# Attention: divide finished pairs of heads by their sums instead of every block of probabilities, and turn and mask the even mixer's probabilities in halves of 64 rows

**Trace summary.** The page is one execution under the profiler, slowest core; times in us unless marked ns, Lnnn a source line. Parts: engine busy times, 40 slices in busy tenths (PEclk is TensorE's granted clock), DMA queues, the critical chain, the costliest instruction groups (busy, mean ns, idle before and its releaser), DMA issues.

```text
span 3389.6 us, 47920 instructions
## 1 busy us (share of the span) xinstructions
PE 3334.5 (98%) x18368; PEld 2740.6 (81%) x18368; DVE 2094.2 (62%) x2991; ACT 1541.7 (45%) x2418; POOL 2007.8 (59%) x2336
## 2 busy tenths in 40 slices
PE   9999999999999999999999999999999999999999
PEld 8888868888888888758888886788788877888887
DVE  5556776644764477876645678326766685238667
ACT  4334554333533355575333547434444566334444
POOL 6555655555655557754665558555655676546664
PEclk9999999999999999999999999999999999999999
DMA  5223303233232412202332220123222210332321
GB/s 175 81 86 120 104 26 120 80 112 112 81 106 87 136 61 94 84 2 85 125 112 100 81 87 23 61 90 125 100 100 87 92 60 14 98 114 88 111 100 62
DMA packets 89267, 303.42 MB, mean 90 GB/s; under 512 B 10448, under 2 KB 15056, under 8 KB 88656
## 3 DMA queue, kind: packets, MB, share of 16 engines
q1 hardware_dynamic: 86928, 298.27, 26.0%
q10 hardware_dynamic: 2112, 2.10, 0.2%
HBM read 296.13 MB, written 2.10 MB: 88 GB/s over the span
## 4 chain that ended last, share of the span: by engine, by line
PE 44%; DVE 10%; issue 2%; POOL 1%; ACT 1%; DMA 0%; DVEq 0%; ACTq 0%; POOLq 0%
PE bank L426 8%; PE bank L427 8%; PE bank L428 8%; PE bank L983 3%; PE bank L985 3%; PE bank L984 3%; PE bank L1324 1%; DVE red L1347 1%; PE scores L1270 1%; PE bank L2437 1%; PE bank L1289 1%; PE bank L2438 1%; PE bank L2439 1%; POOL extra_lo L415 1%; DVE sqsum L584 1%
## 5 line engine op out<-in xcount | busy, mean ns | idle before, releaser
L415 POOL TENSOR_TENSOR w_lo<-w_raw,w_hi 128x256 fp32r<-128x256 f32 x1754 | 1380.2, 822 | 1048.8 <-ACT w_hi L388 798.4
L426 PE MATMUL bank<-xh,w_hi 128*128 128x512 f32 x2544 | 994.2, 391 | 4.1 <-issue 1.5
L428 PE MATMUL bank<-xh,w_lo 128*128 128x512 f32 x2544 | 988.6, 389 | 0.0
L427 PE MATMUL bank<-xl,w_hi 128*128 128x512 f32 x2544 | 988.4, 389 | 0.0
L388 ACT ACTIVATE w_hi<-w_raw 128x1024 fp32r<-128x1024 f32 (+2 forms) x485 | 498.9, 1039 | 672.4 <-DMA w_raw<-in_ffn_up 272.1
L426 PEld LDWEIGHTS bank<-xh,w_hi 128*128 128x128 f32 x2544 | 477.8, 188 | 103.8 <-issue 3.2
L428 PEld LDWEIGHTS bank<-xh,w_lo 128*128 128x128 f32 x2544 | 477.6, 188 | 99.8
L427 PEld LDWEIGHTS bank<-xl,w_hi 128*128 128x128 f32 x2544 | 477.9, 188 | 96.7 <-issue 0.5
L1106 DVE TENSOR_TENSOR y_tok<-y_tok,bank 128x512 f32<-128x512 f32 x232 | 157.5, 685 | 224.0 <-PE bank L985 224.0
L415 POOL TENSOR_TENSOR extra_lo<-extra_raw,w_hi 128x256 fp32r<-128x256 f32 x208 | 187.1, 932 | 138.9 <-ACT w_hi L388 119.4
L1140 DVE TENSOR_TENSOR work<-bank,sqsum 128x512 f32<-128x512 f32 x88 | 60.7, 690 | 268.1 <-PE bank L428 268.1
(11 more groups left out here) (460 smaller groups left out, 6170.9 us busy)
## 6 DMA issues: line engine op xcount, KB each, us to landing
w_raw<-in_ffn_up SPq DMA_DIRECT2D x176, 512.0 KB, 3.5
w_raw<-in_b_ffn_up SPq DMA_DIRECT2D x64, 512.0 KB, 3.6
extra_raw<-in_ffn_down SPq DMA_DIRECT2D x52, 512.0 KB, 4.5
w_raw<-in_b_gates SPq DMA_DIRECT2D x48, 512.0 KB, 3.5
extra_raw<-in_b_ffn_down SPq DMA_DIRECT2D x40, 512.0 KB, 4.6
w_raw<-in_od_in SPq DMA_DIRECT2D x33, 512.0 KB, 3.6
w_raw<-in_b_in SPq DMA_DIRECT2D x24, 512.0 KB, 3.8
w_raw<-in_ffn_down SPq DMA_DIRECT2D x20, 512.0 KB, 3.5
```

Of the source, the lines that this page charges most:

```text
L415: ins = pool.tensor_tensor(lo_of(g, part), raw_of(g, part), hi_of(g, part).bitcast(F32), ALU.subtract)
L426: pe.matmul(out, wh, hi, start=first, stop=False)
L427: pe.matmul(out, wh, lo, start=False, stop=False)
L428: return pe.matmul(out, wl, hi, start=False, stop=last)
```

**Old kernel.**

| what | value |
|---|---|
| median of 3 runs | 3391.56 us (3388.77 to 3391.95) |
| the profiled execution | 3391.45 us, span 3389.6 us |
| mean granted TensorE clock | 0.998 |
| busy TensorE / VectorE / ScalarE / GpSimd | 98% / 62% / 45% / 59% |
| GpSimd, product of probabilities and inverted sums | 88 times, 151.3 us busy |
| where attention runs, from the span's start | about 429 to 500, 2043 to 2150 and 2763 to 2863 us |

**Computes.**

```python
def windowed_gqa(q, k, v, sink):                       # even mixer
    ...
    s = jnp.where(valid[None, :, None, None], s, -jnp.inf)
    m = jnp.maximum(jnp.max(s, axis=-1, keepdims=True), sk)
    p = jnp.exp(s - m)
    denom = jnp.sum(p, axis=-1, keepdims=True) + jnp.exp(sk - m)
    o = jnp.einsum('bnhgqk,bnkhd->bnqhgd', (p / denom).astype(v.dtype), vw)

def blocked_attention(q, k, v, scale):                 # second block, twice a layer
    def one_block(qblk):
        sc = jnp.einsum('bqhgd,bkhd->bhgqk', qblk, k).astype(jnp.float32) * scale
        p = jax.nn.softmax(sc, axis=-1).astype(v.dtype)
        return jnp.einsum('bhgqk,bkhd->bqhgd', p, v)
```

**Modification.** Probabilities are no longer divided by their sums. VectorE writes each unit's inverted sums into a tile, SyncE sends the inverted sums of a finished pair of heads to DRAM as rows of 512 tokens (elements of 4 bytes) and reads each row back onto 64 partitions, and VectorE multiplies the finished pair's output by them as it leaves PSUM; ScalarE then rounds it, and GpSimd takes the rest (VectorE for the last pair). The even mixer now turns its probabilities as the second block does, as two transposes of 64 rows each, and adds each mask in four matmuls of 64 rows instead of two of 128.

```diff
@@ attend_pe
-                    for side in range(2):
-                        for at, mask in u["masks"]:
-                            mm = pe.matmul(scores[g % 2][:, side, at:at + P], e_ident[:], e_mask[:, mask, :], start=False,
-                                           stop=True, skip_group_check=True)
+                    for at, mask in u["masks"]:
+                        for h in range(2):
+                            for side, rows in enumerate((slice(0, HD), slice(HD, P))):
+                                mm = pe.matmul(scores[g % 2][:, side, at:at + P], e_ident[rows, h, :], e_mask[rows, mask, h, :],
+                                               start=False, stop=h == 1, skip_group_check=True)
...
-                    pe.wait_ge(probs_scaled, g + 1)
-                    if u["rows"]:
...
-                    for side, (done, free) in () if u["rows"] else enumerate(((turned_a, copied_a), (turned_b, copied_b))):
-                        if g:
-                            pe.wait_ge(free, g)
+                    pe.wait_ge(probs_ready, g + 1)
+                    if g:
+                        pe.wait_ge(copied_a, g)
+                        pe.wait_ge(copied_b, g)
+                    for side in range(2):
                         for j in range(u["keys"] // P):
-                            mm = pe.transpose(bank[TURNED + side][:, j * P:(j + 1) * P],
-                                              pbuf[:, g % 4, side, j * P:(j + 1) * P], ident[:])
-                        mm.then_inc(done, 1)
+                            for t, rows in enumerate((slice(0, HD), slice(HD, P))):
+                                at = (side * (u["keys"] // P) + j) * HD
+                                mm = pe.transpose(bank[TURNED + t][:, at:at + HD], pbuf[rows, g % 4, side, j * P:(j + 1) * P],
+                                                  ident[rows, rows])
+                                if (side, j) == (1, u["keys"] // P - 1):
+                                    mm.then_inc(turned_b if t else turned_a, 1)
@@ attend_dve
-                    if g >= 4:
-                        dve.wait_ge(probs_scaled, g - 3)
...
-                    dve.reciprocal(r[:, 8:10], r[:, 4:6]).then_inc(sums_inverted, 1)
+                    dve.reciprocal(inverse[:, hd % 2, :, u["n"]], r[:, 4:6]).then_inc(sums_inverted, 1)
...
-                    dve.wait_ge(head_rounded, hd + 1)
-                    dve.tensor_tensor(u["lo"], bank[HEADS[hd % 2]][:], u["hi"].bitcast(F32), ALU.subtract)\
-                       .then_inc(head_split, 1)
+                    dve.wait_ge(attended, c.units + e + 1)
+                    dve.wait_ge(inverse_spread[hd % 2], 32 * (hd // 2 + 1))
+                    dve.tensor_tensor(u["raw"], bank[HEADS[hd % 2]][:], u["norm"], ALU.mult).then_inc(head_normed, 1)
@@ attend_pool
-                pool.wait_ge(sums_inverted, g + 1)
-                p = pbuf[:, g % 4, :, 0:u["keys"]]
-                pool.tensor_tensor(p, p, red[:, g % 4, 8:10].unsqueeze(2).broadcast_to([P, 2, u["keys"]]), ALU.mult)\
-                    .then_inc(probs_scaled, 1)
+                    pool.wait_ge(head_rounded, hd + 1)
+                    pool.tensor_tensor(u["lo"], u["raw"], u["hi"].bitcast(F32), ALU.subtract).then_inc(head_split, 1)
@@ new: attend_sp, for the last unit of each pair
+                sp.wait_ge(sums_inverted, c.units + s + 1)
...
+                sp.dma_start(inverse_rows[h].rearrange("s (n q) -> q s n", q=P), inverse[:, h], allow_slow_non_contiguous=True)\
+                  .then_inc(inverse_stored[h], 16)
+                sp.wait_ge(inverse_stored[h], 16 * nth)
+                if hd:
+                    sp.wait_ge(head_normed, hd - u["apart"])
...
+                for side in range(2):
+                    sp.dma_start(u["norm"][side * HD:(side + 1) * HD, :], inverse_rows[h, side:side + 1, :].to_broadcast([HD, S]))\
+                      .then_inc(inverse_spread[h], 16)
```

More of the change, by code:

```diff
@@ L206, in build @@
         sb("fill", [P, 48])
+        inverse = sb("inverse", [P, 2, 2, 4])
+        norm_a = sb("norm_a", [P, S])
+        inverse_rows = nc.dram_tensor("inverse_rows", (2, 2, S), F32, kind="Internal").ap()
         sqsum = sb("sqsum", [P, S])
@@ L221, in build @@
         BF16 = mybir.dt.bfloat16
+        even_fixed = [("e_tab", [P, 2560], F32), ("e_wg", [P, 2, P], F32), ("e_small", [P, 14], F32),
+                      ("e_nsink", [P, 6, 2], F32), ("e_mask", [P, 2, 2, P], BF16), ("e_ident", [P, 2, P], BF16), ("e_fill", [P, 64], BF16),
+                      ("e_pw", [P, 2, S], F32), ("e_u", [P, 2, S + 16], F32), ("e_a", [P, 2, S + 16], F32),
+                      ("e_qk", [P, 8, S], F32), ("e_v", [P, 2, S], F32)]
         e_tab, e_wg, e_small, e_nsink, e_mask, e_ident, _, e_pw, e_u, e_a, e_qk, e_v, m_hi, m_lo = over(
[L223 to L227, removed]
+            "hh", *even_fixed, ("m_hi", [P, KD, S], F32R), ("m_lo", [P, KD, S], F32R))
+        m_raw = over("hh", *[(n + "_", s, d) for n, s, d in even_fixed], ("m_gap", [P, KD, S], F32), ("m_raw", [P, KD, S], F32))[-1]
         odd_fixed = [("o_tab", [P, 2 + 2 * P], F32), ("o_small", [P, 234], F32), ("o_a", [32, 2], F32),
@@ L260, in build @@
             ("mm_hi", [P, KD, S], F32R), ("mm_lo", [P, KD, S], F32R))[2:]
+        ya_raw, _, _, yb_raw = over(
+            "hh", *[(n + "___", s, d) for n, s, d in tab2], ("ya_gap", [P, 4, S], F32), ("ya_raw", [P, 4, S], F32),
+            ("bt_gap", [P, 2, S], F32), ("yb_gap", [P, 4, S], F32), ("yb_raw", [P, 4, S], F32))[3:]
         c_raw = over("hh", *[(n + "__", s, d) for n, s, d in tab2 + head2 + mid2], ("c_raw", [P, QR + KR, S], F32))[-1]
@@ L300, in build @@
         scores_ready, rowmax_ready, probs_ready = sem("scores_ready"), sem("rowmax_ready"), sem("probs_ready")
-        sums_inverted, probs_scaled = sem("sums_inverted"), sem("probs_scaled")
+        sums_inverted, head_normed = sem("sums_inverted"), sem("head_normed")
+        inverse_stored, inverse_spread = ([sem(f"{n}{i}") for i in range(2)] for n in ("inverse_stored", "inverse_spread"))
         turned_a, turned_b, copied_a, copied_b = sem("turned_a"), sem("turned_b"), sem("copied_a"), sem("copied_b")
@@ L1279, in attend_pe @@
                     u, g = units[s - BEHIND], c.units + s - BEHIND
-                    pe.wait_ge(probs_scaled, g + 1)
-                    if u["rows"]:
-                        if g:
[L1283 to L1292, removed]
-                    for side, (done, free) in () if u["rows"] else enumerate(((turned_a, copied_a), (turned_b, copied_b))):
-                        if g:
-                            pe.wait_ge(free, g)
-                        for j in range(u["keys"] // P):
-                            mm = pe.transpose(bank[TURNED + side][:, j * P:(j + 1) * P],
-                                              pbuf[:, g % 4, side, j * P:(j + 1) * P], ident[:])
-                        mm.then_inc(done, 1)
+                    pe.wait_ge(probs_ready, g + 1)
[3 more added lines that the diff above has]
+                    for side in range(2):
+                        for j in range(u["keys"] // P):
+                            for t, rows in enumerate((slice(0, HD), slice(HD, P))):
[4 more added lines that the diff above has]
+                                    mm.then_inc(turned_b if t else turned_a, 1)
                 if s < n and units[s]["joint"]:
@@ L1317, in attend_pe @@
                     if u["n"] == 0 and hd >= 2:
-                        pe.wait_ge(head_split, hd - 1)
+                        pe.wait_ge(head_normed, hd - 1)
                     if s - BEHIND - 1 in ready:
@@ L1329, in turned_part @@
         def turned_part(turned, g, u, t):
[L1331 to L1334, removed]
+            return (turned[g % 2][:, :, 0:u["keys"]].rearrange("p a (j t q) -> p a j t q", t=2, q=HD)[:, :, :, t, :],
+                    bank[TURNED + t][:, 0:u["keys"]].rearrange("p (a j q) -> p a j q", a=2, q=HD))
         def attend_dve(dve, ch, c, units, turned, early=()):
@@ L1362, in attend_dve @@
                         ch.link(dve.tensor_tensor(r[:, 4:6], r[:, 4:6], r[:, 6:8], ALU.add))
-                    dve.reciprocal(r[:, 8:10], r[:, 4:6]).then_inc(sums_inverted, 1)
+                    hd = c.heads + u["head"]
+                    if u["n"] == 0 and hd >= 2:
+                        dve.wait_ge(inverse_stored[hd % 2], 16 * (hd // 2))
+                    dve.reciprocal(inverse[:, hd % 2, :, u["n"]], r[:, 4:6]).then_inc(sums_inverted, 1)
                 if 0 <= s - BEHIND < n:
@@ L1372, in attend_dve @@
                     u, hd = units[e], c.heads + units[e]["head"]
-                    dve.wait_ge(head_rounded, hd + 1)
-                    dve.tensor_tensor(u["lo"], bank[HEADS[hd % 2]][:], u["hi"].bitcast(F32), ALU.subtract)\
-                       .then_inc(head_split, 1)
+                    dve.wait_ge(attended, c.units + e + 1)
+                    dve.wait_ge(inverse_spread[hd % 2], 32 * (hd // 2 + 1))
```

(81 more changed lines are left out.)

**Predicted.** The prediction took TensorE to bound attention nearly everywhere, with short waits. From 3391.6 us it took 8 for the second block and 4 for the even mixer, the trip hidden: 3379.5 us, range 3368 to 3389.

**After the run.** Run time went up by 3.5%.

The kernel after takes 3509.19 us (median of 4 runs, 3505.08 to 3512.3) against 3391.76 us: a ratio of 1.0347, 95% interval 1.0331 to 1.0364, or 117.4 us slower. The profiled execution took 3509.05 us, span 3507.3 us, mean granted clock 0.986 instead of 0.998.

The account below looks back on a forecast made before the run.

Parts of the forecast that it names:

- the 12 us: Whole kernel: the gain forecast, 8 us from the second block and 4 us from the even mixer.
- The trip is hidden behind four units, 9 to 12 us.: Attention, once per pair of heads: the trip through DRAM has about four units, 9 to 12 us, before VectorE needs it.
- The strongest way to a slower time: the trip takes longer than four units, 1 us at each of 22 pairs, 3400 us.: Attention: 4-byte stores and read back outlast four units, VectorE stands before each normalisation, about 3400 us; slower had chance 0.10.
- The sum: Whole kernel: 3391.6 us less 8 for the second block and 4 for the even mixer, about 3379.5 us.
- GpSimd sets the pace of the grouped units; half of TensorE's 15.4 us of waiting comes back, 8 us.: Second block: removing GpSimd's products, 1.9 us a unit, returns half of TensorE's waiting in two layers, 8 us.
- to keep their pace: Second block, latent units: the pairs keep their loop of shared scores, maximum and exponentials.
- The half-row turns and masks save 4 us in the even mixer.: Even mixer: half-row transposes save about 6 us over 24 units, doubled masks give back 0 to 2; 4 us counted.
- the next limit: Even mixer: VectorE, busy 38.68 of 44 us, soon paces the units.
- The last pair's longer tail is covered.: Attention, last pair: other matmuls cover its longer tail, so no cost was counted.

**Why the prediction was wrong.**

The forecast was 3379.5 us, 12 us faster, 8 of them from the second block and 4 from the even mixer, with the trip through DRAM hidden. The kernel takes 3509.2 us, 117.4 slower. The main cause is the store of the inverted sums as neighbouring 4-byte elements: with the same 4 KB stored in runs of 32 bytes (the rows then hold the sums in another order), and the reads back and waits unchanged, the time falls by 95.3 us to 3413.9. The second cause is a shift of the large tensors by 64 bytes: putting the addresses back takes another 19.7 us off in the kernel without a trip, to 3393.0 us, and shifting the kernel before alone costs it 18.3 us. That kernel, with the trip left out and the addresses restored, takes 1.0003 (0.9994 to 1.0012) of the time before: the 12 us are not there even without the two losses. No run has both the store in longer runs and the old addresses; 3413.9 less 19.7 gives an estimate of 3394 us.

- **"The trip is hidden behind four units, 9 to 12 us."** This step failed. In the first pair the store alone holds up the read back for 11.0 us, and VectorE begins its product 14.7 us after the store was issued, though it was ready for it after 10.8 (four units took 9.05 us before). VectorE stands 82.7 us in front of products and reciprocals for the trip; the other 13 us or so of the store's 95.3 were not taken apart (behind the first store the granted clock was 0.75 or less in three stretches of 10 us in the even mixer). For the latent units four units of slack were not there either: two pairs finish closely one behind the other (their stores are 4.3 us apart with runs of 32 bytes), and SyncE sends the second store only after the first pair's read back, 12.4 us behind the first store. The step had no row of a small store to DRAM; it took the trip as hidden by the number of units alone.
- **"The strongest way to a slower time: the trip takes longer than four units, 1 us at each of 22 pairs, 3400 us."** The mechanism was the right one and the size was off: 95.3 us over 22 pairs are 4.3 us each.
- **The reach of the change.** The sum counted attention only. But the new tile of 64 bytes moved everything declared behind it by 64 bytes (and by another 2048, which cost nothing), and the matmuls whose weights are loaded from the MLPs' hidden tensors went from 226 to 233 ns apiece, 3192 of them in the kernel. This cost 18 to 20 us and stood nowhere in the prediction, though the kernel before has the unused tile that sets these addresses, and the change declares its new tile next to it.
- **"GpSimd sets the pace of the grouped units; half of TensorE's 15.4 us of waiting comes back, 8 us."** This failed. The windows that it rested on had TensorE busier there than GpSimd (44.38 against 42.12 of 48 us), so they did not show the pace. With the products gone, the trip left out and the addresses restored, GpSimd is busy 16.3 instead of 42.1 us of 48 in the grouped units and TensorE still waits: it is busy 44.2 of 48 and 46.7 of 52 us, against 44.4 and 47.9. By the starts of VectorE's row maxima the grouped units gained about 1.9 us in two layers and the latent ones lost 3.3. GpSimd, which already takes the rests of queries and keys, now takes those of finished pairs too, and they start where VectorE takes its maximum; the two-element operations behind the maximum take 11.0 us a layer, as before (11.1). The Trainium skill, "SBUF — State Buffer", under "Who interferes with whom", says that a VectorE instruction with two SBUF inputs contends with a GpSimd instruction that reads SBUF, and that the later one blocks until the first has ended; the trace agrees, with ends 0.01 to 0.02 us apart. The latent units, which the prediction took to keep their pace, became slower, and no run shows why.
- **"The half-row turns and masks save 4 us in the even mixer."** The direction was right and the size was off. With the turns and masks alone in the kernel before, TensorE's work in four units fell from 9.05 to 8.43 us, but the four units took 8.80 instead of 9.05 us, about 1.5 us over 24 units by estimate; the kernel took 3391.3 us, 1.0000 (0.9990 to 1.0009). The prediction named VectorE as the next limit (it is busy 8.14 of the 8.80 us) and still let two thirds of TensorE's saving through, where four tenths came. In the change without the trip and with the old addresses even that is gone: four units take 9.24 us, and behind the maximum of one of the four a two-element operation of VectorE lasts 0.97 to 1.12 us, while GpSimd takes a finished pair's rest; in the kernel before two of the four lasted 0.36 and 0.50 us, and the others 0.16. No run isolates this delay.
- **"The last pair's longer tail is covered."** This held: without the trip and with the old addresses, the stretch from the last row maximum of the second block's first layer to the first one of its second layer is 623.3 us, against 623.9 before, and from the last one of the even mixer to the first one of the second block 1556.3 against 1555.8.

**What to carry to other kernels.**

A transfer that an engine waits for is costed from its form, from the issue to the completion on which the next step waits, and not from its bytes: 4 KB took 11 us as neighbouring 4-byte elements and 1.4 us as runs of 32 bytes. A new tile is part of a change's cost even if nothing hot uses it, because it moves what is declared behind it; it belongs behind the hot tensors or in the padding that is already there. Work taken off an engine that is not the limit, or off the limit by more than the next engine's slack, is worth what the new pace allows, and here that was nothing.

**What the runs showed of the hardware.**

- Neighbouring 4-byte stores to DRAM: the packets of 1024 elements are recorded within 1 us, yet the read back that waits for their completion is issued 11.0 us after the store (8.2 to 11.1 in the pairs of one layer of the second block); the same elements 512 bytes apart land in 2.7 us (median of 22). Which distance suffices was not tried.
- TensorE's weights from tensors moved by 64 bytes: 233 instead of 226 ns a matmul, with the streamed operand at its old address. Matmuls with neither operand moved (`xh`, `w_hi`) kept their 389 to 392 ns of modelled length, and weights moved by 2048 bytes left the others at the 393 and 389 ns of before (398 and 394 with the 64). Other offsets were not tried.
- Half-row turns run denser: sixteen in 0.66 us, twelve in 0.54 to 0.59 us, against 0.82 us for six full-row turns of the same probabilities as those twelve.
